# Gate up-projection in one stacked product, stick-breaking blocks grouped by kind, and an evacuation moved ahead of masked copies

## The diff under test

The gates' two fp32 factors are each split into a rounded part and a rest, stacked in 96 rows (three groups of 32: high·high, rest·high, high·rest) and multiplied by one fp32r product for each half of the tokens, where two fp32 products stood. ScalarE writes the rounded up-weights, VectorE their rest and the three groups of the other factor; the small weight is loaded six times, not twice. The stick-breaking blocks lie by kind instead of by head: bank 6 and the 512-column buffers hold both query blocks on the first keys for both heads, bank 7 and the 256-column buffers the block of the second queries on the second keys for both. The cumulative sums become products of 256, 512 and 256 columns, once for each part. In the odd chunks VectorE evicts the transposed heads before it does the masked copies of the level.

```diff
@@ -178,13 +178,15 @@
         att = work[:, 4096:5120]
         att_x = work[:, 5120:5632]
         g_bias = work[:, 4096:4608]
-        g_alpha = work[0:2 * GR, 4608:5120]
+        alpha_raw = work[0:6 * GR, 4608:5120]
+        alpha_parts = narrow[0:6 * GR, 1024:1536]
+        ga_parts = narrow[0:6 * GR, 1536:1536 + T * P]
         att_junk = work[:, 2048:2304]
         g_e2 = g_b
         tri_r, one_r = narrow_hi[:, 768:896], narrow_hi[:, 896:1024]
-        s_hi, s_lo = ([w[:, 384 * i:384 * i + 384] for i in range(2)] for w in (narrow_hi, narrow_lo))
-        sa = [work[:, 2048 + 768 * i:2432 + 768 * i] for i in range(2)]
-        sp_ = [work[:, 2432 + 768 * i:2816 + 768 * i] for i in range(2)]
+        s_hi, s_lo = ([w[:, 0:512], w[:, 512:768]] for w in (narrow_hi, narrow_lo))
+        sa = [work[:, 2048:2560], work[:, 2560:2816]]
+        sp_ = [work[:, 2816:3328], work[:, 3328:3584]]
         k_head = [work[:, 3584 + 256 * i:3840 + 256 * i] for i in range(2)]
         s_m = [work[:, 2048 + 384 * i:2432 + 384 * i] for i in range(2)]
         rope_m1 = work[:, 3072:3328]
@@ -214,7 +216,6 @@
         half = sb("half", [P, 8])
         ssum = sb("ssum", [P, 40])
         rstd = sb("rstd", [P, 24])
-        ga_t = work[0:2 * GR, 2048:2048 + T * P]
         idle = sb("idle", [P, 2])
         mx = sb("mx", [P, 4])
         nmx = sb("nmx", [P, 4])
@@ -238,6 +239,7 @@
         silu_ready = sem("silu_ready")
         res_added = sem("res_added")
         ga_landed, ga_ready, gat_done, gat_ready, u_done, u_ready = (sem(n) for n in ("ga_landed", "ga_ready", "gat_done", "gat_ready", "u_done", "u_ready"))
+        alpha_hi_ready, alpha_ready = sem("alpha_hi_ready"), sem("alpha_ready")
         ua_ready, ue_ready, g_ready, b_done, b_ready = (sem(n) for n in ("ua_ready", "ue_ready", "g_ready", "b_done", "b_ready"))
         gd_ready, ge_ready, gq_ready, lev_done, lev_copied = (sem(n) for n in ("gd_ready", "ge_ready", "gq_ready", "lev_done", "lev_copied"))
         att_ready, go_done, gy_ready, gg_ready = (sem(n) for n in ("att_ready", "go_done", "gy_ready", "gg_ready"))
@@ -323,8 +325,8 @@
             first_piece(7)
             sp.dma_start(ga_raw.rearrange("p (k n) -> p k n", k=KT), we_d[:, :, G_A:G_A + GR]).then_inc(ga_landed, 16)
             sp.dma_start(g_bias, gla_alpha_bias.to_broadcast([P, GH * DH])).then_inc(bias_landed, 16)
-            for r in range(2):
-                sp.dma_start(g_alpha[GR * r:GR * r + GR, :], gla_alpha_up[0]).then_inc(alpha_landed, 16)
+            for r in range(6):
+                sp.dma_start(alpha_raw[GR * r:GR * r + GR, :], gla_alpha_up[0]).then_inc(alpha_landed, 16)
             sp.dma_start(gla_g[:, :], gla_norm.to_broadcast([P, GV])).then_inc(gla_g_landed, 16)
             block_of(we_d, G_QK + CW, B_GQK)
             with sp.Fori(0, 4) as i:
@@ -481,9 +483,9 @@
                                 pattern=[[0, GH], [1, P]], channel_multiplier=2 * t - 1).then_inc(att_ready, 1)
 
 
-            def strictly_before(buf, signal):
-
-                v = buf.rearrange("p (a q) -> p a q", q=P)[:, 0:3:2, :]
+            def strictly_before(buf, par, signal):
+
+                v = buf.rearrange("p (a q) -> p a q", q=P)[:, 0:3 - par:2 - par, :]
                 g.affine_select(out=v, in_=v, compare_op=ALU.is_gt, fill=0.0, base=0,
                                 pattern=[[0, 2], [1, P]], channel_multiplier=-1).then_inc(signal, 1)
 
@@ -498,7 +500,7 @@
                 for par in range(2):
                     pool.wait_ge(ssp_ready, i * 2 + (par + 1))
                     g.tensor_tensor(idle_p[:, par:par + 1], idle_p[:, par:par + 1], idle_p[:, par:par + 1], ALU.add)
-                    strictly_before(sp_[par], ssel_ready)
+                    strictly_before(sp_[par], par, ssel_ready)
                 if turned:
 
                     pool.wait_ge(v_written, 16 * (i - 1))
@@ -507,7 +509,7 @@
                 for par in range(2):
                     pool.wait_ge(sw_ready, i * 2 + (par + 1))
                     g.tensor_tensor(idle_p[:, 2 + par:3 + par], idle_p[:, 2 + par:3 + par], idle_p[:, 2 + par:3 + par], ALU.add)
-                    strictly_before(sa[par], swm_ready)
+                    strictly_before(sa[par], par, swm_ready)
 
             with pool.Fori(0, SBH // 2 - 2) as i:
                 two_heads(i)
@@ -697,6 +699,11 @@
                 for t in range(T):
                     squares(xs[:, t, :], ssum[:, t:t + 1], junk)
 
+            def alpha_high():
+
+                act.wait_ge(alpha_landed, 16 * 6)
+                a.activation(alpha_parts, alpha_raw, ACT.Copy).then_inc(alpha_hi_ready, 1)
+
             def gates_log():
 
                 act.wait_ge(ua_ready, 1)
@@ -708,7 +715,7 @@
             for c in range(C_MIX):
                 b, par, lev = B_GQK + c, c % 2, 2 * (c - C_SBQK)
                 if c == 0:
-                    ahead(b, between=among(x_prep, {0: [], 1: [], 3: [gates_split], 5: [x_squares]}))
+                    ahead(b, between=among(x_prep, {0: [], 1: [], 3: [gates_split], 5: [x_squares], 7: [alpha_high]}))
                 elif c == 1:
                     ahead(b, between={2: [gates_log]})
                 else:
@@ -747,7 +754,7 @@
                 piece(b, 6)
                 for par in range(2):
                     act.wait_ge(sarg_done, i * 2 + (par + 1))
-                    a.activation(sa[par], ps[:, 6 + par, 0:384], ACT.Exp).then_inc(sw_ready, 1)
+                    a.activation(sa[par], ps[:, 6 + par, 0:512 - 256 * par], ACT.Exp).then_inc(sw_ready, 1)
                 for s in range(7, 12):
                     piece(b, s)
                 evac(1, i * 2 + (C_MIX + 1), ys[:, 0, bass.ds(i * CW, CW)], r0, ACT.Silu)
@@ -1034,9 +1041,20 @@
                 scale = SB_SCALE if c in QUERIES else 1.0
                 v.tensor_scalar(dst, ps[:, 5, :].rearrange("p (h q) -> p h q", h=2), scale, None, ALU.mult).then_inc(t_free_d, 1)
 
+            def alpha_low():
+
+                rows = slice(4 * GR, 6 * GR)
+                dve.wait_ge(alpha_hi_ready, 1)
+                v.tensor_tensor(alpha_parts[rows, :], alpha_raw[rows, :], alpha_parts[rows, :].bitcast(F32), ALU.subtract).then_inc(alpha_ready, 1)
+
             def gates_taken():
+
+                down = ps[0:2 * GR, 6, 0:T * P]
                 dve.wait_ge(gat_done, 1)
-                v.tensor_copy(ga_t, ps[0:2 * GR, 6, 0:T * P]).then_inc(gat_ready, 1)
+                v.tensor_copy(ga_parts[0:2 * GR, :], down).then_inc(gat_ready, 1)
+                v.tensor_copy(ga_parts[4 * GR:6 * GR, :], down).then_inc(gat_ready, 1)
+                dve.wait_ge(gat_ready, 1)
+                v.tensor_tensor(ga_parts[2 * GR:4 * GR, :], down, ga_parts[0:2 * GR, :].bitcast(F32), ALU.subtract).then_inc(gat_ready, 1)
 
             def gates_biased():
 
@@ -1065,14 +1083,14 @@
                     ahead(b, between=among(x_prep, {0: [], 1: [], 3: [gates_split]}))
                     dve.wait_ge(rstd_ready, 1)
                 elif c == 1:
-                    ahead(b, between={0: [gates_taken], 1: [gates_biased], 3: [log_gates], 6: [sums_taken]})
+                    ahead(b, between={0: [alpha_low, gates_taken], 1: [gates_biased], 3: [log_gates], 6: [sums_taken]})
                 else:
                     ahead(b, between={1: [] if par else [lambda: heads_out(c - 1)], 2: [lambda: decayed(lev)], 3: [lambda: copied(lev)], 5: [lambda: decayed(lev + 1)]})
                 evac(par, c, stg[par][:, 1, :], r1)
+                if par:
+                    heads_out(c - 1)
                 if c >= C_SBQK:
                     copied(lev + 1)
-                if par:
-                    heads_out(c - 1)
 
 
             dve.sem_inc(sy_ready, 2)
@@ -1085,11 +1103,11 @@
                 dve.wait_ge(att_ready, 2)
                 for par in range(2):
                     dve.wait_ge(sz_done, i * 2 + (par + 1))
-                    v.tensor_scalar(sa[par].bitcast(I32), ps[:, 6 + par, 0:384].bitcast(I32), ABS, None, ALU.bitwise_and).then_inc(sabs_ready, 1)
+                    v.tensor_scalar(sa[par].bitcast(I32), ps[:, 6 + par, 0:512 - 256 * par].bitcast(I32), ABS, None, ALU.bitwise_and).then_inc(sabs_ready, 1)
                 for par in range(2):
 
                     dve.wait_ge(slog_ready, i * 2 + (par + 1))
-                    v.scalar_tensor_tensor(out=sp_[par], in0=ps[:, 6 + par, 0:384], scalar=0.0, in1=sa[par],
+                    v.scalar_tensor_tensor(out=sp_[par], in0=ps[:, 6 + par, 0:512 - 256 * par], scalar=0.0, in1=sa[par],
                                            op0=ALU.max, op1=ALU.add).then_inc(ssp_ready, 1)
 
                 def keys_rest():
@@ -1451,10 +1469,10 @@
                     ins.then_inc(t_done, 1)
 
             def gates_up():
-                pe.wait_ge(gat_ready, 1)
-                pe.wait_ge(alpha_landed, 32)
+                pe.wait_ge(gat_ready, 3)
+                pe.wait_ge(alpha_ready, 1)
                 for t in range(T):
```

(54 more changed lines are left out.)

## What the kernel has to compute

```python
z = h @ w_in
sb_q, sb_k, sb_v, sb_g, gq, gk, gv, gg, ga = jnp.split(z, ...)
# stick-breaking, per head and block of 128 queries
z = q_blk @ k.T * scale
mask = key_pos[None, :] < q_pos[:, None]
log_stay = jnp.where(mask, jax.nn.log_sigmoid(-z), 0.0)
later = lax.cumsum(log_stay, axis=3, reverse=True) - log_stay
w = jnp.where(mask, jnp.exp(jax.nn.log_sigmoid(z) + later), 0.0)
o_a = w @ v
# gates of the linear attention: ga is 256 x 16, alpha_up 16 x 512
log_f = jax.nn.log_sigmoid((ga @ alpha_up + alpha_bias)) / 16.0
# gated linear attention with cumulative sums of log_f as decays
```

## The kernel as it stood

| | us |
|---|---|
| median of 3 runs (811.17 to 811.66) | 811.28 |
| profiled execution, own time | 811.11 |
| its span in the profile | 809.4 |
| PE busy | 798.0 (99%), 4148 matmuls |
| PE weight loads busy (overlap PE) | 681.9 (84%) |
| DVE busy | 462.4 (57%) |
| ACT busy | 411.5 (51%) |
| POOL busy | 118.7 (15%) |
| PE on the chain that ended last | 96% |

### One profiled run, no edit

The page is one execution under the profiler, slowest core; times in us unless marked ns, Lnnn a source line. Parts: engine busy times, 40 slices in busy tenths (PEclk is TensorE's granted clock), DMA queues, the critical chain, the costliest instruction groups (busy, mean ns, idle before and its releaser), DMA issues.

```text
span 809.4 us, 11754 instructions
## 1 busy us (share of the span) xinstructions
PE 798.0 (99%) x4148; PEld 681.9 (84%) x4148; DVE 462.4 (57%) x670; ACT 411.5 (51%) x613; POOL 118.7 (15%) x215
## 2 busy tenths in 40 slices
PE   9999999999999999999999999999999999999996
PEld 7878888888888888888888888888899999978885
DVE  5556665755555454656455655355566667754554
ACT  6644444445555464564545545345555555544452
POOL 7501232200001020131000010050000000000222
PEclk9999999999999999999999999999999999999998
DMA  9965655656666666643567566566554454435512
GB/s 313 292 189 146 173 166 158 182 159 179 178 184 180 178 188 181 204 158 125 189 193 215 168 187 198 156 184 184 167 152 138 128 173 159 155 112 171 200 57 104
DMA packets 78013, 140.16 MB, mean 173 GB/s; under 512 B 9032, under 2 KB 14320, under 8 KB 77840
## 3 DMA queue, kind: packets, MB, share of 16 engines
q1 hardware_dynamic: 76368, 137.21, 56.9%
q10 hardware_dynamic: 1440, 1.84, 0.7%
q0 software_dynamic: 160, 0.52, 0.2%
HBM read 136.93 MB, written 2.62 MB: 172 GB/s over the span
## 4 chain that ended last, share of the span: by engine, by line
PE 96%; issue 1%; DVE 1%; ACT 1%; POOLq 0%; POOL 0%; ACTq 0%; DVEq 0%
PE ps L1313 24%; PE ps L1315 24%; PE ps L1314 24%; PE ps L1693 2%; PE ps L1694 2%; PE ps L1695 2%; PE ps L1335 2%; PE ps L1776 1%; PE ps L1736 1%; PE ps L1735 1%; PE ps L1737 1%; PE ps L1370 1%; PE ps L1747 1%; PE ps L1496 1%; PE ps L1449 1%
## 5 line engine op out<-in xcount | busy, mean ns | idle before, releaser
L923 DVE TENSOR_TENSOR w_lo<-raw,w_hi 128x1024 fp32r<-128x1024 f32 x239 | 302.8, 1268 | 292.3 <-ACT w_hi L605 291.7
L605 ACT ACTIVATE w_hi<-raw 128x1024 fp32r<-128x1024 f32 x236 | 249.9, 1059 | 299.2 <-PE ps L1315 284.7
L1313 PE MATMUL ps<-w_hi,a_hi 128*128 128x512 f32 x868 | 341.6, 394 | 0.2 <-issue 0.2
L1315 PE MATMUL ps<-w_hi,a_lo 128*128 128x512 f32 x868 | 338.3, 390 | 0.0
L1314 PE MATMUL ps<-w_lo,a_hi 128*128 128x512 f32 x868 | 338.0, 389 | 0.0
L1315 PEld LDWEIGHTS ps<-w_hi,a_lo 128*128 128x128 f32 x868 | 162.9, 188 | 34.5
L1313 PEld LDWEIGHTS ps<-w_hi,a_hi 128*128 128x128 f32 x868 | 163.1, 188 | 33.6 <-DVE w_lo L923 0.8
L1314 PEld LDWEIGHTS ps<-w_lo,a_hi 128*128 128x128 f32 x868 | 163.1, 188 | 32.5
L1693 PE MATMUL ps<-a_hi,w_hi 128*128 128x256 f32 x160 | 45.8, 286 | 0.0
L1695 PE MATMUL ps<-a_lo,w_hi 128*128 128x256 f32 x160 | 45.3, 283 | 0.0
L1694 PE MATMUL ps<-a_hi,w_lo 128*128 128x256 f32 x160 | 45.3, 283 | 0.0
(11 more groups left out here) (261 smaller groups left out, 793.6 us busy)
## 6 DMA issues: line engine op xcount, KB each, us to landing
raw<-in_w_in_even SPq DMA_DIRECT2D x111, 512.0 KB, 3.7
raw<-in_w_in_odd SPq DMA_DIRECT2D x48, 512.0 KB, 3.7
raw<-in_w_out_even SPq DMA_DIRECT2D x32, 512.0 KB, 4.4
raw<-in_w_out_odd SPq DMA_DIRECT2D x32, 512.0 KB, 3.6
raw<-in_w_kv_up SPq DMA_DIRECT2D x16, 512.0 KB, 3.9
raw<-in_w_q_up SPq DMA_DIRECT2D x16, 384.0 KB, 3.3
xs<-in_x SPq DMA_DIRECT2D x6, 256.0 KB, 8.4
even<-in_final_norm SPq DMA_DIRECT2D x1, 1024.0 KB, 6.2
```

What stands on the lines that cost most here:

```text
L605: return a.activation(w_hi[:, ring, 0:w], raw[:, s, 0:w], ACT.Copy)
L923: return v.tensor_tensor(w_lo[:, ring, 0:w], raw[:, s, 0:w], w_hi[:, ring, 0:w].bitcast(F32), ALU.subtract)
L1313: m.matmul(acc, a_hi[:, k, tok], hi, start=first, stop=False)
L1315: ins = m.matmul(acc, a_lo[:, k, tok], hi, start=False, stop=last)
```

## Forecast, written ahead of the run

TensorE, busy 99% of the span, was taken to bound the kernel throughout. Savings of 1.45 + 0.8 + 1.3 less 0.1 for small delays gave 3.45 us, so 807.8 us, range 806.9 to 809.0.

## Timing with the edit

| | before | after |
|---|---|---|
| median of 6 runs each, us | 811.22 (810.61 to 811.81) | 807.10 (806.91 to 807.61) |
| span of the profiled execution, us | 809.4 | 805.3 |
| PE busy, us (share) | 798.0 (99%) | 795.3 (99%) |
| DVE busy, us | 462.4 | 463.8 |
| ACT busy, us | 411.5 | 410.9 |

What follows compares the result with a forecast made beforehand.

Steps and rivals of the forecast that it cites:

- The three savings: In TensorE's stream: gate products 1.45 us, cumulative sums 0.8 us, waits for transposed heads 1.3 us.
- The first step: Whole kernel: what leaves TensorE's stream or waits shortens the total nearly whole; other engines' work costs only where TensorE waits.
- The gates' products: Gates' product on TensorE: two fp32r products at 0.46 us replace fp32 products moving the chain by 1.91, saving 1.45 us.
- The cumulative sums: Stick-breaking turns: a group of sums takes 0.94 us instead of 1.14, saving 0.8 us over four turns.
- The two waits: Two places where TensorE waits 1.4 us for transposed heads' eviction: with eviction first both should go, saving 1.3 us.
- VectorE's new gate chain: VectorE before the gates' product: two copies and two subtractions, 1.8 us, ending near 41.8, ahead of the product at 42.94.
- The 0.1 us set aside for small delays: Allowance for small delays, place not named: 0.1 us taken off the summed savings.
- The strongest way to the other side: Crowded opening: cast, four loads and longer gate chain delay weight parts some 5 us, about 813 us; slower had chance 0.04.

## Review

### Why the prediction was right, and where its sizes were off

The main cause of the outcome: TensorE, busy 99% of the span, lost about 4.1 us of its own stream (807.10 us against 811.22): 1.6 us in the gates' product, 1.5 us in two waits for transposed heads, 0.9 us in the cumulative sums of four turns. The forecast was 807.8 us, within 806.9 to 809.0. The three savings came where they were expected; the saving was put at 3.45 us and was 4.12, and all three terms were too small.

- The first step, that whatever leaves TensorE's stream reaches the end, held nearly to the last hundredth. The lead gained by the fourth turn of the stick-breaking heads is 4.06 us, and 446 us later 4.03. With each part put in alone TensorE's starts moved by 1.59, 1.55 and 0.91 us, which add to 4.05 where the full change gave 4.06: no part leans on another.
- The gates' products, put at 1.45 us saved, saved 1.63; this term was too small. The groups themselves were right, 1.91 us against 0.46. Put at nothing was what the plain fp32 group costs its neighbours: the fp32r product ahead of it cost 0.32 us and the one behind it 0.33, against 0.23 and 0.24 beside an fp32r group. The extra behind stands behind the plain fp32 score products too (0.31 us); the extra ahead does not stand ahead of them (0.23 us), so it isn't a cost of fp32 as such, and its cause stays open. With this part alone the kernel took 809.66 us against 811.41. The Trainium skill, "FP8 and Floating Point Precision", section "TensorE Precision Notes", has true fp32 make four passes through the array; the trace agrees roughly, with 0.96 us for one fp32 product of 512 columns against 0.23 for one of fp32r.
- The cumulative sums, put at 0.94 us a group, took 0.94 (1.14 before). The four turns gave 0.93 us where the sum had 0.8: turns shorten by 0.23 or 0.24 us where 0.20 was read from the group's bounds; 0.21 us of this lies in the group, unrounded, and 0.02 in the products right behind it, for a reason that stays open. The prediction didn't say why the old form was slow. It had as many columns, but half its products had 128, and the weight loads start no closer than 0.11 us to each other, twice what 128 columns would take at 0.23 us for 512. That the number of narrow products decides is shown: with the product of the full block cut in two again, same columns, the group took 1.15 us and the kernel 808.02, and nothing of this saving was left.
- The two waits, put at 1.3 us, gave 1.53 (0.81 and 0.72). Eviction first was enough by itself: with that order alone the kernel took 809.65 us against 811.41 and both listed waits were gone. This term was too small because the list of waits counts a pause only from the modelled end of the last product. A product that starts 0.23 us after the other has a duration of 0.39 us, so about 0.16 us of each pause is hidden. By the same token "both waits should go" was not wholly true: at the first place the eviction still ends last, at 116.17, and the transposes start 0.40 us after the product before them, 0.17 us late. At a third place, which the change leaves as it was, they start 0.28 us late, right behind the same eviction. What would end these pauses wasn't tried.
- VectorE's new gate chain, put at 1.8 us and an end near 41.8, took 1.92 us of work, began 0.3 us later than counted and ended at 42.27, ahead of the product at 42.80. Only about half of the expected room was left, but TensorE waited for nothing there.
- The 0.1 us set aside for small delays wasn't used: the difference is -0.03 us at the first paired product and -0.02 at the last one ahead of the gates. The strongest way to the other side, weight parts coming late in the crowded opening, didn't happen; with the gates' part alone, four added loads and all, the distance to the kernel before changed by under 0.04 us from the first paired product (18.52 us) to the gates' product.

### What to carry to other kernels

When one engine is busy nearly all the time, price a change by the distances between starts of its instructions in the rows, neighbours included: durations hide latency, and a list of waits hides the part of a pause that a modelled end covers. Cutting a small fp32 product into rounded parts stacked along the rows paid here, where a contraction of 32 rows became one of 96; and merging narrow products of one weight paid where one streamed in less time than its weight load takes. What other engines must hand over first should be written first, ahead of work that is needed later.

### What the runs showed of the hardware

- The fp32r product of 512 columns right behind a plain fp32 group costs 0.31 to 0.33 us, behind an fp32r group 0.23 or 0.24: 0.33 behind the gates' group, 0.31 behind the score products. Ahead of the fp32 group it cost 0.32 us where the group's weights had 32 rows (the gates) and 0.23 where they had 128 (the scores); with fp32r weights of 96 rows it cost 0.23. Whether rows or type make the extra ahead isn't shown.
- A product of 96 rows costs what one of 128 rows costs: two of 512 columns took 0.46 us, 0.23 each.
- An fp32r product of 128 columns costs as much as one of 256: in the sums of one part, one product of 256 columns and two wide ones took 0.47 us, and with the first cut in two of 128 the same columns took 0.58 us. The 0.11 us between them is the spacing of two weight loads in the rows of the sums.
